# High parts of three query units moved from GpSimd to ScalarE in the last two layers

## The chip, the cores and the metric

The kernel runs on one core of a Trainium2 chip. A core has five engines that work side by side and meet only at semaphores: TensorE (PE; its weight loads are listed as PEld), VectorE (DVE), ScalarE (ACT), GpSimd (POOL) and SyncE (SP), which here issues the weight transfers. Each engine takes its instructions strictly in the order of its own program. The metric is device time of one execution in microseconds. The median of three runs is 1551.63 us (1551.57 to 1554.55).

## The reference, cut to what matters

The model is a block of attention, MLP and gated embedding, followed by two layers of another kind (`hybrid_layer`), which the change concerns. All is computed in float32. Cut to its core, one of those layers is:

```python
h = rms_norm(x, norm_g)                       # x: 528 tokens (512 and 16 meta tokens) x 1024
q, k, v, gate_a, u_b, gate_b, q_idx, k_idx, w_idx, merge = split(h @ w_in)
q = rope(rms_norm(q)); k = rope(rms_norm(k)); q_idx, k_idx = rope(q_idx), rope(k_idx)
score = sum_h(relu(q_idx_h @ k_idx) * w_idx_h)     # picks the keys that each query sees
attn = softmax attention of q on the chosen k, v
y_a = (attn * silu(gate_a)) @ w_a
y_b = (multiscale_pool(u_b) * silu(gate_b)) @ w_b
x = x + (sigmoid(merge_a) * y_a + sigmoid(merge_b) * y_b) @ w_out
```

There are 8 heads of 64 for `q` and 8 for `q_idx`, so each makes four blocks of 128 columns.

## The kernel before, in words

**Units.** All weights are cut into units of 1024 x 128, kept as a tile of 128 partitions x 8 chunks x 128 columns (512 KB). A stream of 208 units runs through the kernel in one fixed order; units of even number live in slot 0 and those of odd number in slot 1 of three pairs of tiles: `raw` (as loaded), `whi` and `wlo`. A float32 product is made of three matmuls of a reduced type (fp32r): the weight is split into a high part (its value rounded to that type, `whi`) and a low part (`wlo = raw - whi`), the activations likewise, and TensorE adds high x high, high x low and low x high. So a unit is 8 chunks x 3 matmuls for each stretch of columns: 48 matmuls with 264 columns in the first last layer (528 tokens in two halves), 24 matmuls with 512 columns for most units of the second, which needs no meta tokens there.

**Who does what for a unit.** SyncE loads `raw` of unit n when unit n-2 is split (semaphore `unit_split`, line 640 on). GpSimd's `split` (line 655) waits until TensorE has used up the unit before the last (`unit_used`) and the load has landed (`raw_in0`, `raw_in1`), writes the high part in four pieces of 128x256 (`tensor_scalar`, line 662), and then the low part in four pieces (`tensor_tensor`, line 666), and raises `unit_split`. TensorE waits for `unit_split` before each unit and raises `unit_used` behind it. In the MLP, and for the gated embedding, ScalarE already makes the high parts of a whole unit in one instruction (`weight_high`, line 1644, `gate_high`, line 1703), and GpSimd only the low parts (lines 757 and 777); `weight_high` is also the semaphore that counts these copies.

**The first units of a last layer.** `L_UNITS` is 54. The order begins with the key unit `L_K`, the value unit `L_V`, four index query units `L_QI` to `L_QI+3` and four query units `L_QI+4` to `L_QI+7`. In the first last layer these are units 100 to 109 of the stream, in the second 154 to 163. The first query unit, `L_QI` (units 102 and 156, `QUERY_EXTRA`), is split into tiles of its own (`split_extra`, line 670, into `query_high` and `query_low`), so it holds neither slot of `whi`. From `L_QI+1` on GpSimd splits unit by unit, first one call (line 787) and then a loop.

**Who waits for the query units.** TensorE runs `whole(L_K)`, sums of squares, `whole(L_V)`, `qunit(0)`, the key's squares (line 1210), `qunit(1)`, the turning of the value rows (line 1293), `qunit(2)`, `qunit(3)` and `qunit(4)`, and behind that one the first index scores (line 1275). Ahead of those it waits for `q_ready` of block 3, that is the rotated result of `qunit(3)`. Then come `qunit(5)` to `qunit(7)` with more index scores, then gates and attention.

ScalarE follows: the key's copies, the value rows (line 1797), the key's root (line 1799, which waits for VectorE's mean of the key's squares, and so for line 1210 on TensorE), and then in turn `q_out(c)`, which copies a query block out of PSUM (line 1814 on) and swaps the halves of its heads with four short copies (`swapped`, line 1783), and `high_part(c)` (line 1775), which rounds a normed chunk of the input. The normed input is used by the gate units later.

VectorE makes the reciprocal of the root, the key (`kT`, `kiT`), and then per block `normed` of the next chunk (line 2384), the low part of the chunk (line 2390, waits for `high_part`), and the rotation of the query block in three operations (lines 2479, 2482 and 2485, the last of which raises `q_ready`).

The two functions at the heart of this, in the kernel before:

```python
q_out(0)
high_part(0)
q_out(1)
high_part(1)
```

is ScalarE's order (line 1827), and GpSimd's is

```python
split_extra(n)
split(n // 2, 1, False)
with pool.Fori(n // 2 + 1, (n + L_UNITS) // 2 - 1) as i:
    for s in range(2):
        split(i, s, False)
```

Of the kernel before, what the change touches and what calls it, by code (L numbers as in the profile page):

```python
# [14 lines left out]
F32 = mybir.dt.float32  # L15
F32R = mybir.dt.float32r
ALU = mybir.AluOpType
ACT = mybir.ActivationFunctionType
# [3 lines left out]
DC = D // P  # L22
# [18 lines left out]
PIECE = 2  # L41
# [12 lines left out]
U_GU = U_WO + DC  # L54
U_DOWN = U_GU + 2 * FC
# [85 lines left out]
def build(nc, io, known):  # L141

    ctx = ExitStack()
    with ctx:
# [127 lines left out]
        MLP_EXTRA = U_GU + 2  # L272
        PLE_EXTRA = [U_PLE + PLE_C + m for m in range(4)]
        QUERY_EXTRA = [U_LAYER + l * L_UNITS + 2 for l in range(LAYERS)]

        def extra_part(n, low, k, count=1):

# [21 lines left out]
        def full(ps):  # L299
            return ps[:, :, 0:TH]  # L300

        def halves(ap):
            return ap.rearrange("p (a t) -> p a t", a=2)
# [272 lines left out]
        def value_rows():  # L576
            return relu[0:72, 0, :]
# [7 lines left out]
        def unit_ready(n):  # L585

            return n + 1
# [64 lines left out]
        def _(pool):  # L652
            elsewhere = 0

            def split(i, s, first, free=None):
                if not first:

                    pool.wait_ge(ty.sem("unit_used"), free or 2 * i + s - 1)
                pool.wait_ge(ty.sem(f"raw_in{s}"), 16 * i + 16)
                hold(pool)  # L660
                for c in range(0, DC, PIECE):
                    ins = pool.tensor_scalar(whi[s][:, c:c + PIECE], raw[s][:, c:c + PIECE], 1.0, 0.0, ALU.mult, ALU.add)  # L662
                ins.then_inc(ty.sem("unit_high"), 1)
                pool.wait_ge(ty.sem("unit_high"), 2 * i + s + (1 - elsewhere))
                for c in range(0, DC, PIECE):
                    ins = pool.tensor_tensor(wlo[s][:, c:c + PIECE], raw[s][:, c:c + PIECE],  # L666
                                             whi[s][:, c:c + PIECE].bitcast(F32), ALU.subtract)
                ins.then_inc(ty.sem("unit_split"), 1)
# [112 lines left out]
            for l, n in enumerate(QUERY_EXTRA):  # L781
                for s in range(2):
                    split(n // 2 - 1, s, False)
                if l:
                    pool.wait_ge(*at("gated_a", (l - 1, plans[l - 1]["slots"] - 1)))
                split_extra(n)
                split(n // 2, 1, False)
                with pool.Fori(n // 2 + 1, (n + L_UNITS) // 2 - 1) as i:
                    for s in range(2):
                        split(i, s, False)  # L790

# [651 lines left out]
        def _(act):  # L1443
# [308 lines left out]
            for l in range(LAYERS):  # L1752
# [5 lines left out]
                def unit_wait(m):  # L1758
                    act.wait_ge(ty.sem("unit_used"), unit_ready(place(l, m)))

                if l == 0:
                    act.wait_ge(*at("x_new", ("ple", DC - 1)))
                    act.dma_start(poolw[:], io["poolw"][l]).then_inc(*tick("poolw_in", l, 16))
                else:
                    for k in range(DC):
                        plain_part(l, k, at("x_new", ("out", l - 1, k)))
                        square(tag, k, x[:, k, :], at("x_new", ("out", l - 1, k)), probs2[:, k % 2, :])
# [27 lines left out]
                swapped(turned_of(0), probs2[:, 1, :], 0).then_inc(*tick("k_turned", l))  # L1795
                unit_wait(L_V)
                act.copy(halves(value_rows()), full(S0)[0:72]).then_inc(*tick("v_rows", l))
                act.wait_ge(*at("k_mean", l))
                act.activation(score[:, 0, :], score[:, 1, :], ACT.Sqrt).then_inc(*tick("k_rms", l))

# [24 lines left out]
                        swapped(turned_of(c + 1), q2[:, c - 4, :], c0).then_inc(*tick("q_turned", (l, c)))  # L1825

                q_out(0)
                high_part(0)
                q_out(1)
                high_part(1)  # L1830
                act.wait_ge(*at("v_turned", l))
                act.wait_ge(*at("tokens", l))
# [956 lines left out]
```

## Time and profile before

| what | value |
|---|---|
| median of three runs | 1551.63 us (1551.57 to 1554.55) |
| profiled execution | 1550.19 us, of which the span from first to last instruction 1548.4 us |
| TensorE matmuls | 1486.4 us busy, 96% of the span |
| weight loads (PEld) | 1205.5 us, 78% |
| VectorE | 933.1 us, 60% |
| GpSimd | 970.5 us, 63% |
| ScalarE | 546.4 us, 35% |
| share of the chain that ended last | TensorE 74%, VectorE 15%, GpSimd 4%, ScalarE 2% |
| mean granted TensorE clock | 0.988 of full speed |

The times come from one execution taken by the hardware profiler. Engines run side by side, so their shares add to more than 100%. The chain that ended last is followed back from the last instruction, at each step to what released it. A timeline lists instructions in order of time; rows of one kind that follow each other are merged, with their count behind `x`, and a bracket gives the idle time ahead of the row and what ended it. The first last layer begins at some 739 us of the span and the second at some 1155 us.

### The profile page before, as it was taken

How to read it: one execution, taken by the hardware profiler on the slowest of the kernel's cores; microseconds unless marked ns; L12 is line 12 of the kernel's file. 1: busy time of each engine (PE TensorE's matmuls, PEld its weight loads, DVE VectorE, ACT ScalarE, POOL GpSimd, SP SyncE). 2: the span in 40 equal slices, each digit the busy share in tenths (PEclk: the TensorE clock that was granted, in tenths of full speed). 3: DMA queues.
4: the chain of work that ended last, by engine and by line, in shares of the span. 5: the costliest groups of instructions: out<-in, count | busy, mean ns of one | idle time of the engine just before them, and what ended most of it. 6: DMA issues, size and time to landing. Idle time of an engine off the chain costs nothing.

```text
span 1548.4 us, 24100 instructions
## 1 busy us (share of the span) xinstructions
PE 1486.4 (96%) x8440; PEld 1205.5 (78%) x8440; DVE 933.1 (60%) x1963; ACT 546.4 (35%) x1253; POOL 970.5 (63%) x1496
## 2 busy tenths in 40 slices
PE   8998989999999999999999989899998999989999
PEld 7776547678778778877999978789997877767777
DVE  7865780567666640037774896944448679884251
ACT  5346672333333310034464333341125623423100
POOL 7533415656565698875886655446898874445685
PEclk9999999999999999999999999999999999999999
DMA  7210001223222233332222221112222222111223
GB/s 261 69 42 28 28 1 43 80 68 95 95 95 95 95 96 96 95 95 82 77 82 82 71 64 47 55 56 76 85 93 68 82 82 69 55 52 58 69 95 109
DMA packets 38350, 119.43 MB, mean 77 GB/s; under 512 B 5616, under 2 KB 8560, under 8 KB 38000
## 3 DMA queue, kind: packets, MB, share of 16 engines
q1 hardware_dynamic: 36144, 114.84, 23.4%
q10 hardware_dynamic: 2112, 3.33, 0.8%
q8 instruction: 60, 0.98, 0.3%
q14 instruction: 34, 0.28, 0.1%
HBM read 116.02 MB, written 2.10 MB: 76 GB/s over the span
## 4 chain that ended last, share of the span: by engine, by line
PE 74%; DVE 15%; POOL 4%; issue 3%; ACT 2%; DMA 1%; SPq 0%; POOLq 0%; DVEq 0%; ACTq 0%
PE ps L800 60%; DVE score L2458 3%; PE ps L1275 3%; DVE score L2457 2%; PE ps L819 2%; PE ps L813 2%; POOL wlo L666 2%; PE ps L1009 2%; PE ps L924 1%; POOL whi L662 1%; PE ps L1358 1%; DVE probs L2557 1%; ACT pts L1596 1%; DVE merge L2518 1%; PE ps L1353 1%
## 5 line engine op out<-in xcount | busy, mean ns | idle before, releaser
L800 PE MATMUL ps<-hh,whi 128*128 128x512 f32 (+1 forms) x1448 | 513.4, 355 | 9.1 <-ACT merge L1869 5.0
L800 PE MATMUL ps<-hl,whi 128*128 128x512 f32 (+1 forms) x1448 | 503.5, 348 | 0.0
L800 PE MATMUL ps<-hh,wlo 128*128 128x512 f32 (+1 forms) x1448 | 502.0, 347 | 0.0
L662 POOL TENSOR_SCALAR whi<-raw 128x256 fp32r<-128x256 f32 x564 | 259.2, 486 | 328.3 <-PE ps L800 326.7
L666 POOL TENSOR_TENSOR wlo<-raw,whi 128x256 fp32r<-128x256 f32 x564 | 439.3, 810 | 11.8
L800 PEld LDWEIGHTS ps<-hh,whi 128*128 128x128 f32 x1448 | 274.2, 189 | 69.5 <-issue 21.7
L800 PEld LDWEIGHTS ps<-hh,wlo 128*128 128x128 f32 x1448 | 274.5, 190 | 34.6
L800 PEld LDWEIGHTS ps<-hl,whi 128*128 128x128 f32 x1448 | 274.3, 189 | 32.5 <-issue 0.7
L757 POOL TENSOR_TENSOR wlo<-raw,whi 128x256 fp32r<-128x256 f32 x160 | 134.8, 874 | 92.7 <-ACT whi L1644 92.7
L2022 DVE TENSOR_TENSOR tmp<-tmp 128x512 f32<-128x512 f32 x12 | 10.8, 900 | 118.3 <-ACT tmp L1682 90.0
L800 PE MATMUL ps<-plain_high,whi 128*128 128x264 f32 (+2 forms) x232 | 74.8, 322 | 6.6 <-POOL wlo L666 6.3
L800 PE MATMUL ps<-plain_high,wlo 128*128 128x264 f32 (+2 forms) x232 | 72.8, 314 | 0.0
L800 PE MATMUL ps<-plain_low,whi 128*128 128x264 f32 (+2 forms) x232 | 72.8, 314 | 0.0
L800 PE MATMUL ps<-acth,whi 128*128 128x512 f32 x176 | 69.7, 396 | 1.9 <-POOL wlo L666 1.9
L1865 ACT ACTIVATE merge<-ps 128x264 f32<-128x264 f32 (+1 forms) x48 | 22.1, 460 | 137.3 <-PE ps L800 137.3
L800 PE MATMUL ps<-acth,wlo 128*128 128x512 f32 x176 | 69.4, 394 | 0.0
L800 PE MATMUL ps<-actl,whi 128*128 128x512 f32 x176 | 69.4, 394 | 0.0
L1644 ACT ACTIVATE whi<-raw 128x1024 fp32r<-128x1024 f32 x40 | 42.1, 1053 | 52.7 <-PE ps L800 52.7
L819 PE MATMUL ps<-const,probs 128*128 128x128 f32 x312 | 53.5, 291 | 5.2 <-DVE probs L2219 4.6
L2457 DVE MAX8 score<-score 128x8 f32<-128x272 f32 (+3 forms) x100 | 56.5, 565 | 2.8
L2272 DVE TENSOR_TENSOR tmp<-ps,rstd 128x512 f32<-128x512 f32 x22 | 15.2, 692 | 67.0 <-PE ps L800 67.0
L2458 DVE MATCH_REPLACE8 score<-score 128x272 f32<-128x272 f32 (+3 forms) x100 | 54.8, 548 | 0.0
(376 smaller groups left out, 2692.3 us busy)
## 6 DMA issues: line engine op xcount, KB each, us to landing
raw<-in_w SPq DMA_DIRECT2D x196, 512.0 KB, 3.5
raw<-in_w SPq DMA_DIRECT2D x16, 128.0 KB, 2.7
out<-x SPq DMA_DIRECT2D x8, 256.0 KB, 4.5
raw<-in_w SPq DMA_DIRECT2D x6, 256.0 KB, 3.6
raw<-in_w SPq DMA_DIRECT2D x4, 384.0 KB, 3.3
x<-in_x SPq DMA_DIRECT2D x2, 512.0 KB, 7.6
cw_k<-in_cw1k SPq DMA_DIRECT2D x1, 1024.0 KB, 5.7
cw_v<-in_cw1v SPq DMA_DIRECT2D x1, 1024.0 KB, 7.7
```

The source lines that it names most:

```text
L662: ins = pool.tensor_scalar(whi[s][:, c:c + PIECE], raw[s][:, c:c + PIECE], 1.0, 0.0, ALU.mult, ALU.add)
L666: ins = pool.tensor_tensor(wlo[s][:, c:c + PIECE], raw[s][:, c:c + PIECE], whi[s][:, c:c + PIECE].bitcast(F32), ALU.subtract)
L757: ins = pool.tensor_tensor(wlo[s][:, c:c + PIECE], raw[s][:, c:c + PIECE], whi[s][:, c:c + PIECE].bitcast(F32), ALU.subtract)
L800: mm = pe.matmul(out, lhs, rhs, start=start and n == 0, stop=stop and n == 2)
L813: mm = pe.matmul(out, extra_part(n, w, k), a, start=k == 0 and t == 0, stop=k == DC - 1 and t == 2)
L819: return pe.transpose(out, rows, id_)
L1009: mm = pe.matmul(X[half * HD:(half + 1) * HD, 1, 0:2 * P].rearrange("p (c q) -> p c q", c=2), vals, pr, start=first, stop=b == len(bl1) - ...
L1275: mm = pe.matmul(ps[0:m, mine[0] % 2 if n <= 512 else a // TH, 0:w], lhs, rhs[:, a:a + w], start=True, stop=True)
L1644: act.activation(whi[s][:], raw[s][:], ACT.Copy).then_inc(ty.sem("weight_high"), 1)
L1865: ins = act.activation(merge[:, c, lo:lo + n], ps, ACT.Tanh, scale=0.5)
L2457: chain(dve.max(top8, sc))
L2458: chain(dve.match_replace(out=sc, in_to_replace=top8, in_values=sc, imm_value=-3e38))
```

## The change

ScalarE gets a function `unit_high(u)` for u = 0, 1, 2, which makes the high part of unit `QUERY_EXTRA[l] + 1 + u` (these are `L_QI+1` to `L_QI+3`) in one `activation` Copy of 128x1024. It waits for the slot to be free and for the load. The first is put behind the value rows, the second behind `q_out(0)`, the third behind `q_out(1)`. GpSimd leaves out the high parts of these three units: it waits for `weight_high` and makes the low parts in four pieces as before. Its loop then begins one pair of units later. Both last layers are changed alike. What is computed stays the same.

```diff
--- before.py
+++ after.py
@@ -272,6 +272,8 @@
         MLP_EXTRA = U_GU + 2
         PLE_EXTRA = [U_PLE + PLE_C + m for m in range(4)]
         QUERY_EXTRA = [U_LAYER + l * L_UNITS + 2 for l in range(LAYERS)]
+        HIGH_UNITS = 3
+        HIGH_BEFORE = U_DOWN - U_GU - 4 + DC
 
         def extra_part(n, low, k, count=1):
 
@@ -784,8 +786,16 @@
                 if l:
                     pool.wait_ge(*at("gated_a", (l - 1, plans[l - 1]["slots"] - 1)))
                 split_extra(n)
-                split(n // 2, 1, False)
-                with pool.Fori(n // 2 + 1, (n + L_UNITS) // 2 - 1) as i:
+                for u in range(HIGH_UNITS):
+
+                    s = (n + 1 + u) % 2
+                    pool.wait_ge(ty.sem("weight_high"), HIGH_BEFORE + HIGH_UNITS * l + u + 1)
+                    for c in range(0, DC, PIECE):
+                        ins = pool.tensor_tensor(wlo[s][:, c:c + PIECE], raw[s][:, c:c + PIECE],
+                                                 whi[s][:, c:c + PIECE].bitcast(F32), ALU.subtract)
+                    ins.then_inc(ty.sem("unit_split"), 1)
+                elsewhere += HIGH_UNITS
+                with pool.Fori(n // 2 + 2, (n + L_UNITS) // 2 - 1) as i:
                     for s in range(2):
                         split(i, s, False)
 
@@ -1758,6 +1768,13 @@
                 def unit_wait(m):
                     act.wait_ge(ty.sem("unit_used"), unit_ready(place(l, m)))
 
+                def unit_high(u):
+
+                    n = QUERY_EXTRA[l] + 1 + u
+                    act.wait_ge(ty.sem("unit_used"), unit_ready((n - 2) if u != 1 else n - 4))
+                    act.wait_ge(ty.sem(f"raw_in{n % 2}"), 16 * (n // 2) + 16)
+                    act.activation(whi[n % 2][:], raw[n % 2][:], ACT.Copy).then_inc(ty.sem("weight_high"), 1)
+
                 if l == 0:
                     act.wait_ge(*at("x_new", ("ple", DC - 1)))
                     act.dma_start(poolw[:], io["poolw"][l]).then_inc(*tick("poolw_in", l, 16))
@@ -1795,6 +1812,7 @@
                 swapped(turned_of(0), probs2[:, 1, :], 0).then_inc(*tick("k_turned", l))
                 unit_wait(L_V)
                 act.copy(halves(value_rows()), full(S0)[0:72]).then_inc(*tick("v_rows", l))
+                unit_high(0)
                 act.wait_ge(*at("k_mean", l))
                 act.activation(score[:, 0, :], score[:, 1, :], ACT.Sqrt).then_inc(*tick("k_rms", l))
 
@@ -1825,8 +1843,10 @@
                         swapped(turned_of(c + 1), q2[:, c - 4, :], c0).then_inc(*tick("q_turned", (l, c)))
 
                 q_out(0)
+                unit_high(1)
                 high_part(0)
                 q_out(1)
+                unit_high(2)
                 high_part(1)
                 act.wait_ge(*at("v_turned", l))
                 act.wait_ge(*at("tokens", l))
```

## Rows read from the trace of the kernel before

**Rows 1.** Waits of TensorE, 744 to 820 us: who for whom, total, times, longest.
```profile
PE ps L800 <- POOL wlo L666: 2.8, 2, 1.8
```
**Rows 2.** Waits of TensorE, 1156 to 1226 us.
```profile
PE ps L800 <- POOL wlo L666: 3.5, 2, 2.0
PE ps L1275 <- DVE qi L2485: 1.4, 1, 1.4
```
**Rows 3.** Chain of waits, 735 to 800 us: start, length, what.
```profile
759.82 5.84 PE ps L800 x48
```
**Rows 4.** Timeline of TensorE, first last layer: start, length, operation [idle before].
```profile
766.51 0.37 PE L800 MATMUL ps<-plain_high,whi 128*128 128x264 f32 x1
...
773.58 0.39 PE L800 MATMUL ps<-plain_high,whi 128*128 128x264 f32 x1 [0.99 <-POOL wlo L666]
...
781.48 0.39 PE L800 MATMUL ps<-plain_high,whi 128*128 128x264 f32 x1 [1.81 <-POOL wlo L666]
...
789.06 0.52 PE L1275 MATMUL ps<-kiT,qi 64*128 64x144 f32 x4
```
**Rows 5.** Busy time by stretch: PE, PEld, DVE, ACT, POOL, PEclk, DMA share, GB/s.
```profile
781.40:789.00 7.60, 7.52 (x48) 7.44 (x48) 7.53 (x9) 1.99 (x4) 7.52 (x9) 0.78 0.20 69
```
**Rows 6.** Timeline of GpSimd, first last layer.
```profile
760.81 2.83 POOL L666 TENSOR_TENSOR wlo<-raw,whi 128x256 fp32r<-128x256 f32 x4
...
773.50 3.32 POOL L662 TENSOR_SCALAR whi<-raw 128x256 fp32r<-128x256 f32 x4
776.90 4.53 POOL L666 TENSOR_TENSOR wlo<-raw,whi 128x256 fp32r<-128x256 f32 x4
```
**Rows 7.** Timeline of VectorE, first last layer.
```profile
767.85 1.61 DVE L2384 SCALAR_TENSOR_TENSOR probs<-x,lvec,keep 128x528 f32<-128x528 f32 x2
...
784.37 0.90 DVE L2390 TENSOR_TENSOR hl<-probs,hh 128x528 fp32r<-128x528 f32 x1
...
787.61 1.13 DVE L2485 TENSOR_TENSOR qi<-probs 128x528 f32<-128x528 f32 x1
...
793.71 1.04 DVE L2390 TENSOR_TENSOR hl<-probs,hh 128x528 fp32r<-128x528 f32 x1 [3.81 <-ACT hh L1775]
...
796.02 0.78 DVE L2485 TENSOR_TENSOR q<-probs 128x528 f32<-128x528 f32 x1
```
**Rows 8.** Costliest groups of the page: the same whole-unit copy elsewhere.
```profile
L1644 ACT ACTIVATE whi<-raw 128x1024 fp32r<-128x1024 f32 x40 | 42.1, 1053 | 52.7 <-PE ps L800 52.7
```
**Rows 9.** Timeline of ScalarE, first last layer.
```profile
753.13 0.59 ACT L1797 COPY relu<-ps 72x528 f32<-72x528 f32 x1 [0.99 <-PE ps L800]
760.59 0.65 ACT L1799 ACTIVATE score<-score 128x528 f32<-128x528 f32 x1 [6.86 <-DVE score L2405]
...
761.74 2.40 ACT L1783 COPY swap<-ps 32x528 f32<-32x528 f32 x4
768.67 0.65 ACT L1775 ACTIVATE hh<-probs 128x528 fp32r<-128x528 f32 x1 [4.53 <-DVE probs L2384]
...
769.96 2.40 ACT L1783 COPY swap<-ps 32x528 f32<-32x528 f32 x4
```
**Rows 10.** Timeline of ScalarE, second last layer.
```profile
1173.24 2.35 ACT L1783 COPY swap<-ps 32x512 f32<-32x512 f32 x4
1180.19 0.65 ACT L1775 ACTIVATE hh<-probs 128x528 fp32r<-128x528 f32 x1 [4.60 <-DVE probs L2384]
```
**Rows 11.** Timeline of TensorE, second last layer.
```profile
1177.77 0.47 PE L800 MATMUL ps<-plain_high,whi 128*128 128x512 f32 x1
...
1185.07 0.50 PE L800 MATMUL ps<-plain_high,whi 128*128 128x512 f32 x1 [1.48 <-POOL wlo L666]
...
1192.90 0.50 PE L800 MATMUL ps<-plain_high,whi 128*128 128x512 f32 x1 [1.99 <-POOL wlo L666]
...
1200.21 0.52 PE L1275 MATMUL ps<-kiT,qi 64*128 64x144 f32 x4 [1.44 <-DVE qi L2485]
```
**Rows 12.** Timeline of TensorE, further on in the first last layer.
```profile
926.24 0.56 PE L800 MATMUL ps<-hh,whi 128*128 128x264 f32 x1 [4.75 <-ACT merge L1869]
```

## The prediction

> **What bounds the kernel.** I read the page first: TensorE is busy 96% of the span and carries 74% of the chain that ended last, so a change off TensorE pays only where TensorE waits. So I asked for TensorE's waits at the start of each of the two last layers, where the change acts. In the first, TensorE waits twice for GpSimd's low parts of a weight unit, 2.8 us [rows 1]. In the second it waits twice for the same, 3.5 us, and once 1.4 us for VectorE's rotation of an index query [rows 2]. Below, Q1 to Q4 are the query units L_QI+1 to L_QI+4; the change treats Q1 to Q3.
>
> The timelines say who is late. In the first last layer Q1 starts at 759.82 [rows 3] and Q2 at 766.51, both with weights long ready; Q3 starts at 773.58 after 0.99 us of waiting and Q4 at 781.48 after 1.81 us [rows 4]. Q2's split had ended at 763.64 (760.81 + 2.83) [rows 6]. GpSimd gets late only where VectorE works beside it: a unit's low parts take 2.83 us with VectorE in a reciprocal and 4.53 us beside its two-input operations, and high and low parts together 7.93 us (773.50 to 781.43) [rows 6], against 6.08 us that TensorE needs for a unit (766.51 to 772.59) [rows 4]. After the 1.81 us wait the granted clock of the stretch is 0.78, partly at the lower level, 1.2 GHz [rows 5]: Q4, with nothing to wait for inside it, takes 7.58 us (781.48 to 789.06) instead of 6.08 [rows 4], 1.5 us more. What comes next, the first index scores (line 1275), needs VectorE's rotation of Q3's result, which is ready at 788.74 (787.61 + 1.13) [rows 7]. So VectorE was only 0.3 us ahead of TensorE there, and in the second layer it was behind.
>
> **What the change removes.** GpSimd loses 12 copies of 128x256 per layer, three units' high parts: 3.32 us a unit beside VectorE [rows 6], some 10 us per layer at most. Were all else in time, TensorE's 6.3 us of waits would be the upper bound of the gain.
>
> **What it adds on ScalarE, and where that stands in line.** Three copies of a whole unit per layer, 1.05 us each, priced by the same copy in the MLP [rows 8]. ScalarE takes its work in order, so what counts is what stands ahead of each copy.
>
> Q1: behind the value rows, 753.13 + 0.59 = 753.72 [rows 9]. High parts to 754.77, low parts alone 2.83, ready at 757.6, before Q1's start at 759.82 [rows 3]. Free of cost.
>
> Q2: behind q_out(0), which stands behind the key root, and that waits for TensorE's key squares and starts at 760.59. q_out(0)'s last copies end at 761.74 + 2.40 = 764.14 [rows 9]. Before, GpSimd had finished both parts by 763.64. Now the high parts are done at 765.19; the low parts run beside VectorE's key and norm operations, so 4.53 rather than 2.83: 769.72. TensorE is ready at 766.51 and waits 3.2 us where it waited for nothing. Q2 then ends at 775.80.
>
> Q3: behind high_part(0) and q_out(1). high_part(0) waits for VectorE's first normed chunk and started at 768.67 [rows 9]; VectorE now has GpSimd's two-input operations beside it instead of its copies, and an operation that took 0.90 beside copies takes up to 1.13 beside those [rows 7], over 3.5 us between nothing and 0.9; I take 0.4: 769.07. Then 0.65 for that step and 3.04 for q_out(1) (769.32 to 772.36) [rows 9], 772.76; high parts to 773.81; low parts 4.53, at 778.34. Before, Q3 started at 773.58: 4.8 us later, of which TensorE waits 2.5 (from 775.80). Q3 takes 6.09 as before (773.58 to 779.67) [rows 4] and ends at 784.43.
>
> Q4 is split whole by GpSimd, as before, directly behind: 7.93 beside VectorE, down to 4.35 alone. I take 7.0, as VectorE is now idle for part of it: 785.3, another wait of 0.9, and Q4 ends at about 791.4.
>
> The index scores need Q3's rotated result: q_out(3), 3.04 behind Q3's end, high_part(3) 0.65, and four VectorE operations: 4.37 beside GpSimd (784.37 to 788.74), 3.09 where GpSimd hardly touches it (793.71 to 796.80) [rows 7]; I take 3.7, between the two. 784.43 + 3.04 + 0.65 + 3.7 = 791.82, just behind Q4's end. Before it was 789.06: **2.76 us later**.
>
> Second last layer, the same steps: q_out(0) ends at 1173.24 + 2.35 = 1175.59 [rows 10]; Q2's high parts 1176.64, low parts 1181.17, TensorE ready at 1177.77, a new wait of 3.4. Q2 takes 5.82 (1177.77 to 1183.59) [rows 11], to 1186.99. high_part(0) from 1180.19 [rows 10] + 0.4, + 0.65 + 3.04 = 1184.28; high 1185.33, low 1189.86; Q3 takes 5.85 (1185.07 to 1190.92) [rows 11], to 1195.71. Index scores at 1195.71 + 3.04 + 0.65 + 3.7 = 1203.10, before 1200.21 [rows 11]: **2.89 us later**.
>
> Nothing behind gives this back: every later unit, score and selection of the layer stands behind these index scores and query units on TensorE, and ScalarE and VectorE wait for the same queries. The weight transfers hang on GpSimd's finished splits and follow a few us behind them; Q4's raw weights are asked for when Q2 is split (769.7) and used at 778.3, so SyncE's queue costs nothing. **Sum:** 2.76 + 2.89 = 5.65 us. The profiled execution, 1550.19 us (span 1548.4), would become 1555.8; the median of the runs, 1551.63, lies 1.4 above it, and on it I forecast 1551.63 + 5.65 = **1557.3 us**.
>
> **Bounds.** Low: 2.83 for the low parts, nothing for VectorE's delay, 3.09 for its four operations. First layer: Q3 ready at 776.24, index scores at 789.11, 0.05 later; second layer 1200.39, 0.18 later: +0.2. High: 0.9 and 4.37 instead of 0.4 and 3.7 give 1.17 more per layer: +8.0. A stretch at the lower clock on Q3 adds 1.5 per layer (Q4's row): +11.0. On Q2 it would be hidden, as Q2 ends 2.5 us before Q3's weights come.
>
> A rule of the Trainium skill, SBUF — State Buffer, "Who interferes with whom", goes further against the change: a VectorE operation with two SBUF inputs and a GpSimd operation that reads SBUF exclude each other for a whole instruction, and the loser blocks fully. In rows: a piece of low parts (2.83 / 4 = 0.71) would wait out one VectorE operation of 0.78 [rows 7] each time, 4 x 1.49 = 5.96 us a unit. The trace has 4.53 [rows 6], so here the two slow each other but less than by that rule.
>
> **Rivals.**
> 1. GpSimd and VectorE exclude each other wholly now that GpSimd starts into a running VectorE: 1.4 us more on Q3 per layer, +5.65 + 2.8 = 8.5, 1560.1 us. Against it stand the 4.53 of the row above. 0.04.
> 2. The new wait of over 3 us lets the clock fall and it stays low into Q3. For it: 0.99 and 1.81 us of waiting led to 0.78 [rows 5], and after 4.75 us of idling a matmul stream is slow too (0.56 for the first 128x264 against 0.37) [rows 12, 4]. Against it: 1.48 and 1.99 in the second layer led to no longer Q4 [rows 11], and a fall on Q2 is hidden. +5.65 + 3.0, 1560.3 us. 0.08.
> 3. The low parts run nearly alone, since VectorE now idles behind ScalarE: 2.83 instead of 4.53 on Q3, 1.7 less per layer, +2.3, 1553.9 us: no change that can be told. For it: VectorE does fall idle behind Q3. Against it: VectorE has its norm and rotation work ready in just the stretch of both low parts. 0.14.
> 4. The other side: GpSimd's relief decides. If Q2's weights are there by 766.51 (1177.77) and Q3's when Q2 ends, Q2 to Q4 run without a gap, Q3 ends at 778.7 (1189.4), and the index scores follow 7.39 later, at 786.1 (1196.8): 3.0 + 3.4 us saved, 1545.2 us. For it: the waits on GpSimd are the only ones in the first layer [rows 1]. Against it: ScalarE can't begin Q2's copy before 764.14 [rows 9], so even alone the low parts end at 768.0; it decides only if ScalarE's q_out(0) came 1.5 us sooner. 0.06.
>
> **How the numbers follow.** My forecast has the remaining 0.68. About 0.2%, 3.1 us, is what a measurement of this kernel can tell from no change. Slower: 0.66 of my own case, its low edge left out, with rivals 1 and 2: 0.78. Within: rival 3 and that edge, 0.16. Faster: rival 4, 0.06. The range 1552.0 to 1562.5 goes from the low bound, +0.4, to +10.9, nearly both layers with a slow Q3; it leaves out rival 4 and the outermost cases.
>
> **What would show it.** In the profile after: Q1's low parts end before TensorE wants them; ScalarE's copy for Q2 starts right behind the swap copies near 764.1 and 1175.6; TensorE's longest wait of each layer's start moves from Q4 to Q2, 3.2 and 3.4 us, for the new low parts, then 2 to 3 us on Q3; the first index scores start 2.8 us later in each layer, and the rest is shifted by that. I am wrong if Q2's low parts end before 768, if Q3 starts within 2 us of its old time, or if a later stretch gives the shift back.

## The result, and the profile after

The changed kernel takes 1562.42 us (median of 5 runs, 1558.78 to 1563.7), the kernel before 1551.63 beside it (5 runs, 1547.9 to 1554.55). The ratio of the runs is 1.0061 with a 95% interval of 1.0046 to 1.0076: 9.5 us slower, 7.1 to 11.8 (the two medians lie 10.8 apart). The forecast was 5.65 us slower, within a range of 0.4 to 10.9.

| profiled execution | before | after |
|---|---|---|
| span, us | 1548.4 | 1559.5 |
| ScalarE busy, us | 546.4 | 554.0 |
| GpSimd busy, us | 970.5 | 954.1 |
| mean granted clock | 0.988 | 0.984 |

GpSimd works 16.4 us less and ScalarE 7.6 us more, of which the six new copies are 6.4; the time goes the other way. The waits of TensorE in the two stretches show why. First last layer, after (who for whom, total, times, longest), which answers to [rows 1]:

```profile
PE ps L810 <- POOL wlo L794: 3.9, 2, 2.8
PE ps L1285 <- DVE qi L2505: 1.6, 1, 1.6
PE ps L810 <- POOL wlo L668: 0.5, 1, 0.5
```

Second last layer, which answers to [rows 2]:

```profile
PE ps L810 <- POOL wlo L794: 4.5, 2, 3.1
PE ps L810 <- POOL wlo L668: 1.3, 1, 1.3
PE ps L1285 <- DVE qi L2505: 1.0, 1, 1.0
```

L794 is the new low part of Q1 to Q3, L668 the old one, L810 and L1285 are the matmuls that were L800 and L1275. 2.8 us of waiting became 6.0, and 4.9 became 6.8. TensorE's timeline, first layer, says for which units: start, length, operation, idle before [rows 4]:

```profile
770.43 0.59 PE L810 MATMUL ps<-plain_high,whi 128*128 128x264 f32 x1 [2.84 <-POOL wlo L794]
...
780.08 0.39 PE L810 MATMUL ps<-plain_high,whi 128*128 128x264 f32 x1 [1.04 <-POOL wlo L794]
...
786.75 0.39 PE L810 MATMUL ps<-plain_high,whi 128*128 128x264 f32 x1 [0.55 <-POOL wlo L668]
...
794.46 0.52 PE L1285 MATMUL ps<-kiT,qi 64*128 64x144 f32 x4 [1.60 <-DVE qi L2505]
```

These are Q2, Q3, Q4 and the first index scores. The second layer [rows 11]:

```profile
1187.38 0.79 PE L810 MATMUL ps<-plain_high,whi 128*128 128x512 f32 x1 [3.10 <-POOL wlo L794]
...
1196.94 0.50 PE L810 MATMUL ps<-plain_high,whi 128*128 128x512 f32 x1 [1.40 <-POOL wlo L794]
...
1204.08 0.50 PE L810 MATMUL ps<-plain_high,whi 128*128 128x512 f32 x1 [1.29 <-POOL wlo L668]
1210.93 0.52 PE L1285 MATMUL ps<-kiT,qi 64*128 64x144 f32 x4 [0.98 <-DVE qi L2505]
```

Two executions of one kernel can stand some us apart before these layers begin (e1 below reached the first key squares 5.0 us later than the kernel before, with one spare copy off TensorE ahead of them). So I measure from the key's squares of each layer (758.76 and 1170.28 before, 759.63 and 1176.60 after). From there to the first index scores it was 30.30 and 29.93 us, and is 34.83 and 34.33: **4.53 and 4.40 us more**. Longer waits are 3.2 and 1.9 us of that; most of the rest is Q2, which takes longer in both layers (below), while the first layer loses the slow Q4 that it had before. Behind the index scores, up to the next layer's key squares and up to the last matmul, 0.92 and 0.34 are added. Together 10.2 us in the profiled executions, against 9.5 of the runs. So nearly nine of the ten lie in the two stretches that the prediction spoke of.

ScalarE's timeline, first layer [rows 9], has the three copies of 1.06 us where they were put:

```profile
754.60 1.07 ACT L1776 ACTIVATE whi<-raw 128x1024 fp32r<-128x1024 f32 x1
...
762.61 2.40 ACT L1800 COPY swap<-ps 32x528 f32<-32x528 f32 x4
765.04 1.06 ACT L1776 ACTIVATE whi<-raw 128x1024 fp32r<-128x1024 f32 x1
770.97 0.65 ACT L1792 ACTIVATE hh<-probs 128x528 fp32r<-128x528 f32 x1 [4.87 <-DVE probs L2404]
...
772.25 2.40 ACT L1800 COPY swap<-ps 32x528 f32<-32x528 f32 x4
774.68 1.06 ACT L1776 ACTIVATE whi<-raw 128x1024 fp32r<-128x1024 f32 x1
```

ScalarE is idle for 4.87 us ahead of high_part(0), with Q3's copy queued behind that. GpSimd [rows 6] follows each copy, and does nothing between:

```profile
755.74 2.82 POOL L794 TENSOR_TENSOR wlo<-raw,whi 128x256 fp32r<-128x256 f32 x4 [4.26 <-ACT whi L1776]
766.18 4.19 POOL L794 TENSOR_TENSOR wlo<-raw,whi 128x256 fp32r<-128x256 f32 x4 [7.62 <-ACT whi L1776]
775.81 4.21 POOL L794 TENSOR_TENSOR wlo<-raw,whi 128x256 fp32r<-128x256 f32 x4 [5.44 <-ACT whi L1776]
...
782.50 4.20 POOL L668 TENSOR_TENSOR wlo<-raw,whi 128x256 fp32r<-128x256 f32 x4
```

VectorE [rows 7]: the key's products, the first normed chunks, and the four operations that lead from high_part(3) to the rotated index query.

```profile
765.63 0.70 DVE L2437 TENSOR_TENSOR kT<-probs,score 64x528 f32<-64x528 f32 x1
766.35 1.14 DVE L2439 TENSOR_TENSOR kiT<-probs,keep 64x528 f32<-64x528 f32 x1
767.50 1.13 DVE L2437 TENSOR_TENSOR kT<-probs,score 64x528 f32<-64x528 f32 x1
768.65 1.14 DVE L2439 TENSOR_TENSOR kiT<-probs,keep 64x528 f32<-64x528 f32 x1
769.82 1.80 DVE L2404 SCALAR_TENSOR_TENSOR probs<-x,lvec,keep 128x528 f32<-128x528 f32 x2
...
790.01 1.16 DVE L2410 TENSOR_TENSOR hl<-probs,hh 128x528 fp32r<-128x528 f32 x1 [1.93 <-ACT hh L1792]
791.10 1.24 DVE L2499 TENSOR_TENSOR probs<-qi,const 128x528 f32<-128x528 f32 x1
792.26 1.23 DVE L2502 TENSOR_TENSOR probs<-swap,const 128x528 f32<-128x528 f32 x1
793.53 0.78 DVE L2505 TENSOR_TENSOR qi<-probs 128x528 f32<-128x528 f32 x1
```

In the kernel before, the key's products were:

```profile
764.76 0.70 DVE L2417 TENSOR_TENSOR kT<-probs,score 64x528 f32<-64x528 f32 x1
765.47 0.70 DVE L2419 TENSOR_TENSOR kiT<-probs,keep 64x528 f32<-64x528 f32 x1
766.19 0.81 DVE L2417 TENSOR_TENSOR kT<-probs,score 64x528 f32<-64x528 f32 x1
767.01 0.81 DVE L2419 TENSOR_TENSOR kiT<-probs,keep 64x528 f32<-64x528 f32 x1
```

The windows of after, for the stretch of Q2 and that of Q3 (busy time of PE, PEld, DVE, ACT, POOL, then the granted clock, DMA share, GB/s), which answer to [rows 5]:

```profile
770.43:779.02 8.59, 8.59 (x48) 8.39 (x48) 7.24 (x10) 7.13 (x18) 3.21 (x4) 0.67 0.20 63
780.08:786.20 6.12, 6.12 (x48) 5.91 (x48) 4.64 (x6) 2.68 (x5) 6.04 (x8) 1.00 0.24 86
```

Behind its wait of 2.84 us Q2 runs partly at 1.2 GHz and takes 8.59 us, where it took 6.08. The low stretch that Q4 had in the first layer before now lies on Q2. In the second layer, where no unit was slow before, Q2 takes 8.16 us for 5.82 (granted clock 0.69).

### The profile page after: what moved, and what is told of

It reads as the page before. It is cut to its first block, busy times and chain, and to the rows that moved or that the text cites. A ratio compares the mean times of both kernels' runs of the same rounds, so it can differ in the third digit from the quotient of the medians.

```text
span 1559.5 us, 24070 instructions
## 1 busy us (share of the span) xinstructions
PE 1491.7 (96%) x8440; PEld 1209.1 (78%) x8440; DVE 931.4 (60%) x1963; ACT 554.0 (36%) x1259; POOL 954.1 (61%) x1472
## 4 chain that ended last, share of the span: by engine, by line
PE 73%; DVE 14%; POOL 5%; issue 4%; ACT 3%; DMA 1%; SPq 0%; POOLq 0%; DVEq 0%; ACTq 0%
PE ps L810 58%; PE ps L1285 3%; DVE score L2478 3%; DVE score L2477 2%; PE ps L823 2%; POOL wlo L668 2%; PE ps L829 2%; PE ps L1019 2%; PE ps L934 1%; PE ps L1368 1%; POOL whi L664 1%; POOL wlo L794 1%; DVE probs L2577 1%; ACT pts L1606 1%; DVE merge L2538 1%
## 5 line engine op out<-in xcount | busy, mean ns | idle before, releaser
L810 PE MATMUL ps<-hh,whi 128*128 128x512 f32 (+1 forms) x1448 | 512.6, 354 | 9.3 <-ACT merge L1889 5.0
L810 PE MATMUL ps<-hl,whi 128*128 128x512 f32 (+1 forms) x1448 | 502.8, 347 | 0.0
L810 PE MATMUL ps<-hh,wlo 128*128 128x512 f32 (+1 forms) x1448 | 501.5, 346 | 0.0
L664 POOL TENSOR_SCALAR whi<-raw 128x256 fp32r<-128x256 f32 x540 | 242.7, 476 | 321.7 <-PE ps L810 321.1
L668 POOL TENSOR_TENSOR wlo<-raw,whi 128x256 fp32r<-128x256 f32 x540 | 416.5, 803 | 11.3
L810 PEld LDWEIGHTS ps<-hh,whi 128*128 128x128 f32 x1448 | 273.6, 189 | 69.8 <-issue 21.4
L810 PEld LDWEIGHTS ps<-hh,wlo 128*128 128x128 f32 x1448 | 273.9, 189 | 34.9
L810 PEld LDWEIGHTS ps<-hl,whi 128*128 128x128 f32 x1448 | 273.6, 189 | 32.6 <-issue 0.7
L759 POOL TENSOR_TENSOR wlo<-raw,whi 128x256 fp32r<-128x256 f32 x160 | 134.8, 874 | 92.7 <-ACT whi L1654 92.7
L810 PE MATMUL ps<-plain_high,whi 128*128 128x264 f32 (+2 forms) x232 | 76.3, 329 | 10.6 <-POOL wlo L794 8.4
L2042 DVE TENSOR_TENSOR tmp<-tmp 128x512 f32<-128x512 f32 x12 | 10.8, 902 | 118.2 <-ACT tmp L1692 90.0
L810 PE MATMUL ps<-plain_low,whi 128*128 128x264 f32 (+2 forms) x232 | 74.0, 319 | 0.0
L810 PE MATMUL ps<-plain_high,wlo 128*128 128x264 f32 (+2 forms) x232 | 74.0, 319 | 0.0
L810 PE MATMUL ps<-acth,whi 128*128 128x512 f32 x176 | 69.8, 397 | 2.0 <-POOL wlo L668 2.0
L810 PE MATMUL ps<-actl,whi 128*128 128x512 f32 x176 | 69.6, 395 | 0.0
L810 PE MATMUL ps<-acth,wlo 128*128 128x512 f32 x176 | 69.6, 395 | 0.0
L810 PEld LDWEIGHTS ps<-plain_high,whi 128*128 128x128 f32 (+1 forms) x232 | 44.0, 190 | 16.0 <-POOL wlo L794 9.3
```

Of the source, the lines that this page charges most:

```text
L810: mm = pe.matmul(out, lhs, rhs, start=start and n == 0, stop=stop and n == 2)
```

## The experiments

The theories. **A**, mine: what counts is where the copies stand in ScalarE's order; Q2's and Q3's weights come late by that, and all else is shifted. **B**: the 3 us that ScalarE works more in each layer delay its own results. **C**: GpSimd's low parts cost wherever they run beside VectorE. **D**, formed after the first runs: with the weights in time VectorE's order sets the index scores, and TensorE's waits, gathered into one, let the clock fall. Other rivals are told in the expectations. All were timed in five rounds against the kernel before. This table comes first, as every experiment refers to it. Its middle columns are from one profiled execution each, in us more than the kernel before: from the key's squares to the first index scores (30.30 and 29.93 before), behind the index scores to the next key squares (381.22) and to the last matmul (345.03), and their sum. The last column is the ratio to the kernel before.

| kernel | to index scores, 1st, 2nd | behind, 1st, 2nd | sum | ratio of the runs, 95% interval |
|---|---|---|---|---|
| the change | +4.5, +4.4 | +0.9, +0.3 | +10.2 | 1.0061 (1.0046 to 1.0076) |
| e1 spare copies | 0, 0 | -0.2, -0.1 | -0.3 | 1.0007 (0.9996 to 1.0019) |
| e2 Q2 early | +3.8, +4.5 | -0.2, -0.5 | +7.6 | 1.0061 (1.0042 to 1.0081) |
| e3 Q2, Q3 early | -0.1, -0.1 | +2.4, +1.4 | +3.6 | 1.0025 (1.0011 to 1.004) |
| e4 and Q4 | -0.1, 0 | +2.5, +0.7 | +3.0 | 1.0033 (1.0019 to 1.0047) |
| e5 e4, gap filled | -0.1, 0 | -0.1, 0 | -0.3 | 1.0000 (0.9991 to 1.0009) |
| e6 norm late | -3.1, -3.1 | +1.8, +5.4 | +1.0 | 1.0006 (0.9992 to 1.0021) |
| e7 e4 and norm late | -4.3, -4.2 | +3.1, +2.9 | -2.5 | 0.9984 (0.9973 to 0.9994) |
| e8 rotation first | -1.9, -1.9 | +0.8, +0.8 | -2.2 | 0.9993 (0.998 to 1.0006) |
| e9 e4 and rotation first | -1.9, -2.3 | +1.5, +2.8 | +0.2 | 1.0000 (0.9987 to 1.0012) |
| e10 change and rotation first | +0.5, +1.2 | +0.4, +0.2 | +2.3 | 1.0023 (1.0011 to 1.0036) |
| e11 e4, one chunk first | -4.0, -3.9 | +0.8, +7.2 | +0.1 | 1.0003 (0.9993 to 1.0014) |
| e12 change, filled | +6.2, +5.9 | -0.4, -0.8 | +10.9 | 1.0065 (1.0047 to 1.0084) |

The sums and the ratios (0.001 is 1.55 us) lie within 2.2 us of each other in every row, so the four stretches hold nearly all of what the runs show. What is said below of the clock in a stretch is read from that one execution.

**e1, ScalarE's time alone.** The kernel before, with three copies of 128x1024 at the change's three places; they write input values into tiles that are free then.

```diff
                 act.copy(halves(value_rows()), full(S0)[0:72]).then_inc(*tick("v_rows", l))
+                spare_copy(0)
...
                 q_out(0)
+                spare_copy(1)
                 high_part(0)
                 q_out(1)
+                spare_copy(2)
                 high_part(1)
```

> The kernel before, with nothing taken from GpSimd: ScalarE only makes three extra copies of 128x1024 per layer (from the input into a tile that is free then) at the three places where the change puts its copies. Theory A (the time is lost because GpSimd and then TensorE wait for a copy that stands too late in ScalarE's order): nobody waits for these copies and ScalarE is idle ahead of the steps behind them, so 0 us, within 2. Rival B (ScalarE itself is the engine that becomes late; its 3.2 us per layer delay the query blocks): most of the changed kernel's +9.5 us, at least +5.

Measured: 1552.43 us beside 1551.33, no change that can be told. The groups by line have the copies (here the first two of each layer) at the price of the real ones (busy us, mean ns):

```profile
L1763 ACT ACTIVATE al<-x 128x1024 fp32r<-128x1024 f32 x4 | 4.3, 1063 | 0.1
```

Counted from the key's squares, the index scores stand where they did, to 0.05 us. ScalarE's extra work costs nothing that these runs can tell (interval -0.6 to 2.9 us, where B asked for 5 or more), and B falls.

**e2, Q2's copy early.** It is put behind Q1's, ahead of ScalarE's wait for the key's squares, so that Q3's alone is late. A dictionary holds the places (`HIGH_PLACE`), from which GpSimd's part follows.

```diff
                 act.copy(halves(value_rows()), full(S0)[0:72]).then_inc(*tick("v_rows", l))
                 unit_high(0)
+                unit_high(1)
...
                 q_out(0)
-                unit_high(1)
                 high_part(0)
```

> The changed kernel with one copy moved: Q2's high part is made right behind Q1's, ahead of the key root and q_out(0); Q3's stays behind q_out(1). Theory A: TensorE no longer waits ahead of Q2; VectorE has no GpSimd beside it while it makes the key and the first normed chunks, so q_out(1) is over some 2 us earlier than in the changed kernel, but Q3's low parts still come some 4 us later than in the kernel before. First index scores +2.4 and +2.6 us, together +5 us against the kernel before (+3 to +7). Rival C (what costs is that GpSimd's low parts run beside VectorE wherever they stand): no better than the changed kernel, +8 to +10.

Measured: 1560.08 us, ratio 1.0061, +9.5 us: as bad as the change itself, where I expected half. The time alone is what C forecast; the trace says where it goes. TensorE's only wait for weights, first layer, ahead of Q3:

```profile
778.94 0.59 PE L814 MATMUL ps<-plain_high,whi 128*128 128x264 f32 x1 [4.94 <-POOL wlo L798]
```

Q2 waits for nothing now. Q3 starts 18.77 us behind the key squares (778.94 - 760.17), 1.68 earlier than in the change (20.45), as VectorE's key products find GpSimd idle and take 0.70 each (here the last two of four):

```profile
767.61 0.70 DVE L2448 TENSOR_TENSOR kT<-probs,score 64x528 f32<-64x528 f32 x1
768.32 0.71 DVE L2450 TENSOR_TENSOR kiT<-probs,keep 64x528 f32<-64x528 f32 x1
```

But the wait stands in one piece, 4.94 us (5.34 in the second layer), and Q3, where nothing hides it, takes 8.0 us at a partly low clock. Undoing one of two late copies gained 0.8 us in one layer and nothing in the other: the two delays don't add, they lie over each other.

**e3 and e4, the others early.** e3 moves Q3's copy to behind q_out(0), and e4 gives ScalarE Q4's copy too, behind q_out(1).

```diff
-        HIGH_PLACE = {0: 'values', 1: 'values', 2: 'q_out 1'}
+        HIGH_PLACE = {0: 'values', 1: 'values', 2: 'q_out 0'}
...
+        HIGH_PLACE = {0: 'values', 1: 'values', 2: 'q_out 0', 3: 'q_out 1'}
```

> The changed kernel with two copies moved: Q2's right behind Q1's, Q3's right behind q_out(0), ahead of high_part(0). Theory A: the low parts of Q2 end near 760.5 and those of Q3 near 771 on the clock of the kernel before, ahead of TensorE's need at 766.5 and 772.6, so both new waits go; GpSimd's whole split of Q4 starts when Q2 is used and is about in time. What is late next is VectorE's rotation of Q3's result. -2 us against the kernel before (-4 to +1). Rival C: still slower than the kernel before by 5 us or more, as VectorE and GpSimd disturb each other as much as in the changed kernel.

> As the run with both copies early, and Q4's high part on ScalarE too, behind q_out(1). Theory A: no wait for GpSimd is left at the start of the layers; VectorE's chain of rotations sets the first index scores, 1 to 2 us earlier than in the kernel before in each layer. -2.5 us (-5 to +1). If GpSimd's lateness on Q4 were still what decides, this run would beat the one before it by 2 us or more; if VectorE decides, by less than 1.

Measured: 1554.45 (ratio 1.0025, +3.9 us) and 1555.55 (1.0033, +5.1 us). Both were to be faster. The late weights are gone and with them the whole delay to the index scores (-0.1 in the table): that is A, shown by undoing it. It speaks against C as well, since in e4 GpSimd's low parts of Q3 and Q4 run beside VectorE (4.23 and 4.22 us) and the index scores are not later; the loss lies behind them. But nothing is gained either, and e4, which also takes away e3's wait of 1.2 us for Q4's weights, has the index scores no earlier than e3. TensorE in e4, first layer, and the window behind:

```profile
PE ps L1289 <- DVE qi L2516: 3.3, 1, 3.3
PE ps L814 <- ACT swap L1810: 1.0, 2, 0.6
```

```profile
784.00:792.00 8.00, 5.80 (x27) 5.55 (x28) 7.29 (x9) 3.75 (x8) 7.33 (x8) 0.57 0.20 69
```

No wait for GpSimd is left; all that TensorE saved there it waits for VectorE's rotation, in one piece, 3.3 us, and then the clock is at 0.57 over 8 us, which costs what stands in the columns behind.

**e5, the gap filled.** e4, with some 3 us of added matmuls whose results nobody reads, ahead of the index scores.

```diff
+                        lo, n = cols2(l)[0]
+                        for _ in range(26 * TH // n if n > TH else 26):
+                            pe.matmul(X[:, 1, 0:n], query_high[:, 0], plain_high[:, 0, lo:lo + n], start=True, stop=True)
```

> The run with four early copies, and between Q4 and the first index scores TensorE makes some 3 us of matmuls whose result nobody reads (26 of 264 columns in the first last layer, 13 of 512 in the second), in place of its one long wait for VectorE. Theory D (with the waits for GpSimd gone, VectorE's rotation of Q3's result still sets the first index scores, and TensorE's waiting time, now in one piece of about 3 us, lets the granted clock fall for the units behind it, 2.5 us per layer): the index scores start as in the kernel before, the clock holds at the higher level, and the run comes within 2 us of the kernel before, against +5.1 without the filling. Rival E (the 2.5 us per layer between the first index scores and the middle of the layer have another cause, GpSimd's or ScalarE's): still +4 to +6.

Measured: 1552.07 us beside 1552.31, ratio 1.0000. The window behind the index scores:

```profile
786.00:794.00 8.00, 7.94 (x66) 7.62 (x65) 7.31 (x9) 4.73 (x9) 7.92 (x9) 1.00 0.22 69
```

More work on TensorE, and 5 us less time by the ratios than e4: the clock stays at 1.00, the losses behind are gone, and the index scores stand where they were. So the loss of e4 was the clock after a single long wait, and the index scores are set by VectorE: D holds. e3 was not run filled. Its first layer looks like e4's (a wait of 2.46 us, granted clock 0.65 from 786 to 794 us), but in its second layer no fall followed the wait: the clock fell some 80 us later (0.50 from 1280.0 to 1283.4 us), where the kernel before has 1.00, and why isn't shown.

**e6 and e7, VectorE's order.** All eight normed chunks, which only the gate units need, go behind the index scores, two per query unit; e6 does it to the kernel before, e7 with e4's copies.

```diff
                 q_out(0)
-                high_part(0)
                 q_out(1)
-                high_part(1)
...
-                normed(0)
...
-                    if c + 1 < DC:
-                        normed(c + 1)
-                    norm_low(c)
+                    if c >= 4:
+                        norm_low(2 * c - 8)
+                        norm_low(2 * c - 7)
...
+                    if 3 <= c < 7:
+                        normed(2 * c - 6)
+                        normed(2 * c - 5)
```

> The kernel before, with GpSimd splitting all units whole as it does there; only VectorE's normed chunks and their high and low parts are moved: none stands any more between the first four rotations, and two are made per query unit from Q4 on. Theory D: VectorE's chain to the first index scores is some 7 us shorter, GpSimd is disturbed less, its splits of Q3 and Q4 come earlier, and the index scores start right behind Q4, 3 to 4 us earlier in each layer; if the moved chunks find room beside the later query units, -5 us in all (-7.5 to 0). If GpSimd's splits were what decides at the start of the layers (the relief that the change aims at), the gain would be 1 us or less per layer.

> The run with four early copies together with VectorE's late chunks. Theory D: with VectorE out of the way, ScalarE's early copies can pay: TensorE runs from Q1 to Q4 nearly without a wait and the index scores follow at once; -6 us against the kernel before (-9 to -1), 0 to 2 us better than late chunks alone. If it is no better than these, the copies on ScalarE are worth nothing wherever they stand.

Measured: e6 1553.24 (1.0006, no change), e7 1549.25 (0.9984, 2.5 us faster, 0.9 to 4.2): **e7 beats both kernels.** e6 missed its range (-7.5 to 0), and e7 gained less than half of the 6 us expected. The index scores come 3.1 and 4.2 us earlier per layer, as worked out, and most is given back behind. In the second layer of both the first gate unit waits 2.90 us for the last low parts of the chunks. e6:

```profile
1224.08 0.50 PE L800 MATMUL ps<-hh,whi 128*128 128x512 f32 x1 [2.90 <-DVE hl L2389]
```

```profile
1225.00:1232.00 7.00, 7.00 (x22) 5.85 (x22) 6.55 (x18) 5.12 (x9) 4.46 (x8) 0.51 0.08 32
```

and e7:

```profile
1225.48 0.51 PE L814 MATMUL ps<-hh,whi 128*128 128x512 f32 x1 [2.90 <-DVE hl L2420]
```

```profile
1222.00:1230.00 8.00, 5.09 (x26) 3.84 (x25) 7.70 (x14) 5.62 (x11) 4.63 (x8) 1.00 0.21 67
```

The same wait, once with a fall of the clock behind it and once without. That is most of the difference in the last column behind (5.4 against 2.9).

**e8, e9 and e10, the rotation first.** The normed chunk moves only behind the rotation of the block, one per block as before, and two behind the fourth; e8 in the kernel before, e9 in e4, e10 in the change.

```diff
                 for c in range(8):
...
-                    if c + 1 < DC:
-                        normed(c + 1)
-                    norm_low(c)
...
+                    elif c:
+                        norm_low(c - 1)
+                    for k in {0: (0,), 1: (1,), 2: (2,), 3: (3, 4)}.get(c, ()):
+                        normed(k)
```

> The kernel before with GpSimd's splits as they are; VectorE rotates each of the first four query results before it makes the normed chunk that stood ahead of it, and ScalarE copies the query block first in the same way; from Q5 on the order is as before, so the last chunks are no later. Theory D: first index scores 3 us earlier in each layer, as with all chunks late, and without that run's wait for the last chunks (2.9 us, and a lower clock behind it) at the gate unit: -5 us (-7 to -2). If the gain is lost again before the middle of the layer, -1 to +1.

> The same order of VectorE and ScalarE with four early copies on ScalarE. Theory D: index scores 4 us earlier in each layer, -7 us (-9 to -3), so that ScalarE's copies are worth 1 to 3 us once they stand early and VectorE is out of the way. If they are worth nothing, as the run before.

> The same order of VectorE and ScalarE with the change as it is. Theory A: Q2's copy still stands behind the key root and q_out(0), so TensorE still waits some 3 us ahead of Q2; Q3's copy no longer waits for VectorE's first normed chunk, so Q3 is in time. Index scores about 1 us earlier than in the kernel before in each layer, some 2 us later than with the same order and no change: -2 us against the kernel before (-5 to +2). If the change cost only through VectorE's chunks, this run would be as fast as the one with the same order and GpSimd's whole splits.

Measured: 0.9993, 1.0000 and 1.0023, that is -1.1, 0 and +3.6 us; all three missed their ranges. In e8 the index scores come 1.9 us earlier, not 3, and 0.8 is given back behind. e10 is the useful one: with high_part(0) no longer ahead of Q3's copy, Q3's weights come in time, and Q2's copy alone is late:

```profile
767.06 0.39 PE L810 MATMUL ps<-plain_high,whi 128*128 128x264 f32 x1 [2.84 <-POOL wlo L794]
```

Against e8, which differs from it by the change alone, the index scores are 2.4 and 3.1 us later per layer, and the runs lie at 1.0023 and 0.9993, 4.7 us apart. So Q2's late copy alone costs about the length of its wait (2.84 and 3.10), where Q3's doesn't cover it. e9 is where the kernel before is: 1.9 us of waiting for the rotation is left in each layer, with a low clock behind. The gain of e4's early weights is not to be had by this order.

**e11, one chunk first.** e4 with an order between e4's and e7's, to spare the gate unit's wait (the edit is shown against e7).

```diff
-                    if 3 <= c < 7:
-                        normed(2 * c - 6)
-                        normed(2 * c - 5)
+                    if c == 3:
+                        norm_low(0)
+                    for k in {2: (0,), 3: (1, 2), 4: (3, 4), 5: (5, 6), 6: (7,)}.get(c, ()):
+                        normed(k)
```

> Four weights copied early by ScalarE, as in e4; of VectorE's eight normed chunks only the first stands before the index scores, chunks 1 to 6 follow two per unit behind them, and chunk 7 stands alone at the last query unit as in the kernel before. If VectorE's order sets the index scores (theory A and D), they start 3.7 us earlier in each of the two layers than in e4, and the gate unit no longer waits for the last chunks, as it did in e7: 6 us faster than before (8 to 2). If the time is again given back behind the index scores (the rival), 2.5 us faster than before, as e7.

Measured: 1552.85 us, 1.0003: neither the 6 us nor the rival's 2.5. The index scores come 4.0 and 3.9 us earlier, but in the second layer all of it, and more, is lost behind:

```profile
PE ps L814 <- DVE hl L2420: 2.1, 1, 2.1
```

```profile
1222.00:1230.00 8.00, 7.68 (x24) 6.46 (x25) 7.46 (x21) 5.15 (x9) 4.59 (x8) 0.57 0.26 69
```

The wait at the gate unit is shorter than in e7, 2.1 us against 2.9, yet here the clock falls. It falls once more further on (granted clock 0.66 from 1276 to 1281 us, where the kernel before has 1.00). A shorter wait is no safe gain.

**e12, the change with Q2's wait filled.** Are the waits the cause, or the clock that fell on Q2? The changed kernel, with matmuls that nobody reads ahead of Q2's wait.

```diff
+                        pe.wait_ge(*at("k_mean", l))
+                        lo, n = cols2(l)[0]
+                        for _ in range(12 if n > TH else 24):
+                            pe.matmul(X[:, 1, 0:n], query_high[:, 0], plain_high[:, 0, lo:lo + n], start=True, stop=True)
```

> The changed kernel, with some 2.7 us of added matmuls per layer whose results nobody reads, put ahead of the second unit's wait for its weights. Theory A (late weights for the second and third unit, then VectorE's order, set the index scores): the clock holds on the second unit, it ends 2.5 us earlier, and TensorE then waits that much longer for the third unit's weights; the index scores start where they do in the changed kernel: 8 to 9.5 us slower than before. Rival (the clock that falls on the second unit is what costs): the index scores come about 2.5 us earlier per layer than in the changed kernel: 4 us slower than before or less.

Measured: 1563.05 us, 1.0065, +10.1 us. Q3 and the index scores, first layer, and the windows of Q2 and of Q3:

```profile
779.35 0.59 PE L810 MATMUL ps<-plain_high,whi 128*128 128x264 f32 x1 [3.53 <-POOL wlo L794]
...
795.37 0.52 PE L1285 MATMUL ps<-kiT,qi 64*128 64x144 f32 x4 [1.43 <-DVE qi L2509]
```

```profile
769.70:775.80 6.10, 6.10 (x50) 5.88 (x48) 4.74 (x8) 5.42 (x9) 0.69 (x1) 1.00 0.27 86
779.30:787.40 8.10, 8.05 (x44) 8.06 (x45) 6.37 (x7) 1.75 (x3) 7.37 (x8) 0.63 0.20 65
```

The clock holds on Q2, which takes 6.1 us, and Q3 starts 20.47 us behind the key squares, in the change 20.45 (second layer 20.35 and 20.34): Q3's start is set by the copies, whatever Q2 does. The clock then falls on Q3 behind its wait of 3.53 us, and the index scores come 1.7 and 1.5 us later still. Here I missed: I had them unmoved. The rival (4 us or less) falls, and the low clock on Q2 in the change was hidden, as the prediction said.

## Why the prediction was right, and its size too small

The direction and the mechanism held, step by step; what failed is the size of two terms of the sum, VectorE's delay ahead of high_part(0) and its four operations behind Q3. The measured median, 1562.42, lies just inside the upper end of the range, 1562.5. That end was set for a slow Q3 in both layers, which the change doesn't show, so that the range held is in part luck. Counted from the key's squares (0.87 us later in the first layer):

- **Q1** free of cost: low parts ready at 758.56, before Q1 wants them. Right.
- **Q2's copy** behind q_out(0): forecast at 764.14, at 765.04 less 0.87 = 764.17. The low parts take 4.19 where I took 4.53, so the wait is 2.84 for 3.2; second layer 3.10 for 3.4. Right. Q2 itself took 8.59 us instead of 6.08, which the bounds had as a hidden case; e12 shows that it was hidden.
- **high_part(0)** was the first term too small. I gave 0.4 us to VectorE's delay beside GpSimd, with an end at 0.9 over a stretch of 3.5 us. It came at 770.97 - 0.87 = 770.10, 1.43 later than the 768.67 before [rows 9], beyond even that end. The four key products took 0.70, 1.14, 1.13 and 1.14 where they had taken 0.70, 0.70, 0.81 and 0.81, 1.1 us in all, and the first normed chunk behind them took 0.3 longer. I had scaled by an operation that took 0.90 beside GpSimd's copies and 1.13 beside its low parts [rows 7]; but the first two products had run with GpSimd idle, its split of Q2 being over at 763.64 [rows 6], and the ratio to take there was 1.13 to 0.70. e2 bears this out: with GpSimd idle beside those products, Q3's weights came 1.68 us earlier.
- **Q3** therefore starts at 779.21, forecast 778.34, 0.9 late: 1.03 by high_part(0), a little less by the shorter low parts. The wait ahead of it was to be 2 to 3 us and was 1.04 and 1.40, as the slow Q2 took up the rest; with the clock held on Q2, in e12, it was 3.53 and 3.65.
- **Q4's** wait 0.55 (forecast 0.9) costs nothing in either: the index scores wait for Q3's result, right.
- **The four operations** behind high_part(3) were the second term: I took 3.7 between 3.09 and 4.37, and they took 4.30 (790.01 to 794.31), as GpSimd, shifted by its own waits, was at work beside nearly all of them. With some 0.3 us of small gaps along the way, which the sum left out, that is the other 0.9.

So 0.9 + 0.9 = 1.8 more than the 2.76 of the first layer: 4.53. In the second it is 4.40 for 2.89, with the same two terms (high_part(0) 1.42 later, the four operations 4.25). The high bound of +8.0, built from just these two terms at their upper ends, was the better estimate, though still short: in both cases VectorE ran beside GpSimd, and I went to the middle. The rest is 1.3 us of the profiled executions behind the index scores. In the first layer it goes with the clock: behind a wait of 4.49 us for VectorE's scores that both kernels have, the granted clock is 0.79 over 990.9 to 1006.9 us in the change and 0.89 over 990 to 1006 in the kernel before. No run shows that the change causes this; the interval of the runs, 7.1 to 11.8, has room for it or not.

The rivals: the two engines did not exclude each other wholly (4.19 and 4.21 for the low parts, below the 4.53 of [rows 6]): beside Q2's low parts, 2.82 us alone, VectorE finished three products of 0.70 us alone, 4.9 us of work in 4.19. By the Trainium skill, SBUF — State Buffer, "Who interferes with whom", the port that the two share is an exclusive lock. By the 5.96 that the prediction made of that rule the low parts would be 1.8 us longer than measured; the trace bears out that the two contend, not that one blocks the other fully. The clock staying low into Q3 did not come about in the change (granted clock 1.00 on Q3); Q3 was slow in e2 and e12, where the long wait stood ahead of Q3 itself. The relief of GpSimd, the other side, was wrong by more than its chance says: e3 and e4 give GpSimd's relief in full and gain nothing, since VectorE was only 0.3 us ahead of TensorE in the first layer, and behind it in the second. I had read both rows, and still priced the rival at 3.0 + 3.4 us saved, as if VectorE's normed chunks and rotations would move up with TensorE. It takes e7's other order on VectorE as well, and then it is 2.5 us, not 6.4.

## What to carry to other kernels

A job moved to an engine with idle time starts when that engine's order comes to it: look at what stands ahead of it in the order, and at the wait in that, before its duration (here three copies of 1.06 us per layer cost nothing that can be told while nobody waited for them, e1, and 9.5 us in the same places when GpSimd and TensorE did). Price an operation by a row in which its neighbours work as they will after the change; where two engines slow each other in the new overlap and no row has them apart, take at least the upper end. And before a wait is taken away, look at who is late next by less than that wait, since several short waits turned into one may also cost the clock.

## What the runs showed of the hardware

- VectorE's two-input operations and GpSimd's low parts slow each other by about half or more, and neither waits out the other wholly: a 64x528 product takes 0.70 alone and 1.13 to 1.14 beside GpSimd, four pieces of low parts 2.82 alone and 4.19 or 4.21 beside VectorE.
- A lower clock followed single waits of TensorE of 2.46 (e3), 2.84 and 3.10 (the change, e10), 3.3 (e4), 3.5 (e12) and 4.9 us (e2), and also ones of 1.9 (e9), 2.1 (e11) and 1.81 (the kernel before). It did not follow 2.60 us in e3's second layer, 2.90 in e7's nor 1.99 in that of the kernel before, while the same 2.90 in e6 was followed by 0.51. The length of the wait alone doesn't decide it; what does stays open here.
- Matmuls that nobody reads, put into a wait, can pay for themselves: e5 runs more of them than e4 and is 5 us nearer to the kernel before. But e12 shows the limit: the fall only moved to the next wait.
